# Down granules of the first mixture issued from GpSimd's queue

### What is the reference?

```python
D_MODEL = 1024
SEQ = 256
N_EXPERTS = 8
TOP_K_EXPERTS = 2
D_FF_EXPERT = 7 * D_MODEL // 2

def moe_swiglu(u, w_router, wg, wu, wd):
    bsz, seq, d = u.shape
    xf = u.reshape(bsz * seq, d)
    logits = (xf @ w_router).astype(F32)
    vals, idx = lax.top_k(logits, TOP_K_EXPERTS)
    w = jax.nn.softmax(vals, axis=-1)
    gate = jnp.sum(jax.nn.one_hot(idx, N_EXPERTS, dtype=F32) * w[..., None], axis=1)
    y = jnp.zeros_like(xf)
    for e in range(N_EXPERTS):
        y = y + gate[:, e:e + 1].astype(xf.dtype) * swiglu(xf, wg[e], wu[e], wd[e])
    return y.reshape(bsz, seq, d)
```

### What does the change do?

GpSimd issues the two down granules of every chunk; SP issues the four granules of gate and up. The semaphores that they wait for and raise, the slots and the bytes are as before. GpSimd waits for the slot of the first down granules ahead of `scaled(1)`.

```diff
@@ -2557,7 +2557,37 @@
                 for k in range(KT):
                     pool.tensor_tensor(uT[:, k, :], hT[:, k, :], rstd[:], ALU.mult).then_inc(s_part, 1)
 
+            D1 = mix[0]
+
+            def down_granule(e, c, j):
+
+                w = A["moe_w_down"][bass.ds(e, 1)][:, c, :, SLOT // 2 * j:SLOT // 2 * j + SLOT // 2]
+                dst = ring[:, D1.slots[2], SLOT // 2 * j:SLOT // 2 * j + SLOT // 2]
+                pool.dma_start(dst, w.rearrange("e p n -> p (e n)")).then_inc(D1.land[4 + j], 16)
+
+            held_by = [n for n, _ in stream[:BEFORE_MOE1] if place[n][0] == D1.slots[2]]
+            pool.wait_ge(*freed[held_by[-1]])
+            for j in range(2):
+                down_granule(0, 0, j)
             scaled(1)
+            pool.wait_ge(s_tab, 1)
+            last = pool.value_load(D1.tab[0:1, TABLE:TABLE + 1], min_val=0, max_val=TABLE - 2)
+            with pool.Fori(0, last) as q:
+                e = pool.value_load(D1.tab[0:1, bass.ds(q, 1)], min_val=0, max_val=E1 - 1)
+                for c in range(D1.CH - 1):
+                    for j in range(2):
+                        pool.wait_ge(D1.dn, q * (2 * D1.CH) + (2 * c + j + 1))
+                        down_granule(e, c + 1, j)
+                e = pool.value_load(D1.tab[0:1, bass.ds(q + 1, 1)], min_val=0, max_val=E1 - 1)
+                for j in range(2):
+                    pool.wait_ge(D1.dn, q * (2 * D1.CH) + (2 * D1.CH - 1 + j))
+                    down_granule(e, 0, j)
+            e = pool.value_load(D1.tab[0:1, bass.ds(last, 1)], min_val=0, max_val=E1 - 1)
+            for c in range(D1.CH - 1):
+                for j in range(2):
+                    pool.wait_ge(D1.dn, last * (2 * D1.CH) + (2 * c + j + 1))
+                    down_granule(e, c + 1, j)
+
             M = mix[1]
 
             def expert(w, r):
@@ -2615,7 +2645,7 @@
 
             M = mix[0]
             CH = M.CH
-            for i in range(6):
+            for i in range(4):
                 if i % 2 == 0:
                     sp.wait_ge(*freed[occupant[M.slots[i // 2]]])
                 granule(0, 0, i)
```

### What does the profiler show before the change?

The page is one execution under the profiler, slowest core; times in us unless marked ns, Lnnn a source line. Parts: engine busy times, 40 slices in busy tenths (PEclk is TensorE's granted clock), DMA queues, the critical chain, the costliest instruction groups (busy, mean ns, idle before and its releaser), DMA issues.

```text
span 2035.4 us, 71104 instructions
## 1 busy us (share of the span) xinstructions
PE 1902.1 (93%) x32810; PEld 1675.6 (82%) x32811; DVE 577.4 (28%) x1346; ACT 440.1 (22%) x873; POOL 42.1 (2%) x73
## 2 busy tenths in 40 slices
PE   6979999999999999999999999999999999688798
PEld 4868888888558999999899999999998878566576
DVE  2877733342553201010000101010102353611122
ACT  3351000042663111111110111111112432411112
POOL 0000000000011000000000000000000000100010
PEclk8999999999898999999999999999999999889999
DMA  9618888734574798989999999999997212187995
GB/s 398 269 46 325 340 323 328 283 120 166 208 293 177 290 394 339 390 351 391 422 385 422 389 422 390 422 391 422 386 421 314 83 42 88 53 341 299 429 426 244
DMA packets 68332, 621.66 MB, mean 305 GB/s; under 512 B 7584, under 2 KB 7840, under 8 KB 8480
## 3 DMA queue, kind: packets, MB, share of 16 engines
q1 hardware_dynamic: 62496, 541.65, 66.0%
q0 software_dynamic: 5184, 75.50, 8.9%
q10 hardware_dynamic: 576, 3.42, 0.4%
HBM read 619.50 MB, written 1.05 MB: 305 GB/s over the span
## 4 chain that ended last, share of the span: by engine, by line
PE 70%; DMA 22%; DVE 4%; ACT 2%; issue 1%; SPq 0%; POOLq 0%; DVEq 0%; POOL 0%; ACTq 0%
PE psum L800 25%; DMA ring<-in_moe_w_up 16%; PE psum L574 9%; DMA ring<-in_w_up 5%; PE psum L673 4%; PE psum L690 4%; PE psum L699 4%; PE psum L882 3%; PE psum L786 2%; PE psum L940 2%; PE psum L528 1%; PE psum L1343 1%; PE psum L553 1%; PE psum L859 1%; DMA ring<-in_w_ada.0 1%
## 5 line engine op out<-in xcount | busy, mean ns | idle before, releaser
L800 PE MATMUL psum<-uT,ring 128*64 128x80 f32 (+1 forms) x14336 | 548.0, 237 | 19.9 <-DMA ring<-in_moe_w_up 15.7
L800 PEld LDWEIGHTS psum<-uT,ring 128*64 128x64 f32 x14336 | 528.0, 137 | 36.3 <-DMA ring<-in_moe_w_up 25.1
L800 PE MATMUL psum<-arena,ring 128*64 128x80 f32 (+1 forms) x7168 | 269.7, 236 | 2.3 <-issue 2.3
L800 PEld LDWEIGHTS psum<-arena,ring 128*64 128x64 f32 x7168 | 264.0, 137 | 2.5 <-issue 2.5
L1986 DVE TENSOR_TENSOR arena<-arena,psum 128x288 f32<-128x288 f32 x56 | 25.4, 454 | 698.3 <-PE psum L800 698.3
L1545 ACT ACTIVATE arena<-psum 128x384 f32<-128x384 f32 x56 | 27.5, 490 | 673.0 <-PE psum L800 673.0
L882 PEld LDWEIGHTS psum<-ring,uT 128*32 128x32 f32 x3584 | 104.1, 115 | 40.1 <-DMA ring<-in_w_up 18.5
L882 PE MATMUL psum<-ring,uT 128*32 128x128 f32 x3584 | 110.8, 285 | 27.6 <-DMA ring<-in_w_up 16.0
L1812 DVE SCALAR_TENSOR_TENSOR arena<-ring,cact,arena 128x512 f32<-128x512 f32 x168 | 126.2, 751 | 5.7
L574 PE MATMUL psum<-uT,ring 128*128 128x256 f32 (+1 forms) x496 | 110.8, 384 | 1.8 <-ACT uT L1429 1.8
L574 PEld LDWEIGHTS psum<-uT,ring 128*128 128x128 f32 (+1 forms) x496 | 94.0, 191 | 17.4 <-issue 3.4
(11 more groups left out here) (495 smaller groups left out, 1766.4 us busy)
## 6 DMA issues: line engine op xcount, KB each, us to landing
ring<-in_moe_w_gate SPq DMA_DIRECT2D x112, 1024.0 KB, 11.1
ring<-in_moe_w_up SPq DMA_DIRECT2D x112, 1024.0 KB, 9.9
ring<-in_moe_w_down SPq DMA_DIRECT2D x112, 1024.0 KB, 12.1
ring<-in_w_ada.0 SPq DMA_DIRECT2D x12, 2048.0 KB, 16.6
ring<-in_w_ada.1 SPq DMA_DIRECT2D x12, 2048.0 KB, 14.1
ring<-in_w_ada SPq DMA_DIRECT2D x12, 2048.0 KB, 9.8
ring<-in_w_gate POOLq DMA_DIRECT2D x12, 2048.0 KB, 11.0
ring<-in_w_up POOLq DMA_DIRECT2D x12, 2048.0 KB, 12.0
```

Source lines behind the costliest of these rows:

```text
L800: mm = pe.matmul(out(HD * hc), w[:, c0 + HD * hc:c0 + HD * hc + HD], x, skip_group_check=True, **kw)
```

### How fast was the old version?

| what | before |
|---|---|
| time, median of 3 runs | 2038.64 us (2033.54 to 2043.42) |
| the profiled execution, own time | 2037.02 us |
| its span | 2035.4 us |
| first mixture (matmuls of line 800) | 670.4 to 1554 us |
| PE busy | 93% of the span |
| SP's queue (q1) | 541.65 MB, 66.0% of 16 engines' span |
| GpSimd's queue (q0) | 75.50 MB, 8.9% |
| PE idle at line 800 for moe_w_up, moe_w_gate | 40.8 us, 9.6 us |

### Faster or slower?

Slower: a run takes 0.88% more time than it did.

The change made the kernel slower: 2054.65 us (median of 6 runs, 2047.53 to 2057.59) against 2039.34 us of the kernel before in the same rounds. The ratio is 1.0088, with a 95% interval of 1.0071 to 1.0105, which is 18 us (14 to 21 us); the two medians are 15.3 us apart. The profiled execution took 2055.35 us by itself, with a span of 2053.7 us.

A forecast was written before the change was run, and what follows sets the result against it. From the third tile the first mixture was taken as bound by its weight transfers, 14.92 us a chunk; six bound tiles at 3.7 us add 22 us, less a little for GpSimd's slower start, giving 2057 us, range 2034 to 2069 us.

The forecast's parts named there:

- The stage is bound by the transfers: First mixture, from the third tile: weights bind, 14.92 us a chunk against PE's 13.4 us; the change moves no bytes.
- SyncE's single queue was the order of use: First mixture's weight loads: SyncE was not held up by its waits; issue and service ran gate, up, down.
- Two queues share, and down is carried beside up: Each chunk: down granules are carried before up granules PE needs first; up later by up to 5.0 us, estimated 3.7.
- The price is paid once a tile: Six bound tiles: the shift costs once each, as down granules had ahead are only idle transfer time between tiles.
- The size: Six of eight tiles are bound: 6 x 3.7 = 22 us, from up later by up to two granules, 5.0 us.
- GpSimd's slower start: Deduction in the forecast's sum: 22 us over the bound tiles, less a little for this; no size given.
- at least its share: Second mixture, both queues loading: 2 MB lands in 12.0 us on GpSimd's queue, 17.6 us on SyncE's.
- The way to the other side: Some 30 bound chunks: hidden completion writes cut the period 0.3 us, down not carried ahead: 2028 us; chance of faster 0.12.

### Why was the prediction right?

The forecast was slower, 2057 us, by down granules that get ahead of up granules and cost something once in each bound tile (the third to the eighth tile, whose time is set by the transfers). The kernel took 2054.65 us, against 2039.34 us before.

- The stage is bound by the transfers, and bytes and rate do not change. Right: in mid-tile 426 GB/s before and after, and a chunk takes 14.92 us in both.
- SyncE's single queue was the order of use, so nothing was gained by a second one. Right: PE had waited 40.8 us for up and 9.6 us for gate, each granule being just in time, and never for down.
- Two queues share, and down is carried beside up. Right, and seen in the landings: before, the granules of a chunk landed 2.5 us apart; with the change the second up granule came 4.5 and 4.7 us behind the first in the means of the two traces, and the first down granule 0.5 and 0.3 us behind that. In 3.5 us of such a moment SyncE's queue moved 0.75 MB and GpSimd's 0.71 MB. The Trainium skill, "DMA: Bandwidth & Descriptors", section "Queues, rings and completion order", states that each DMA engine round-robins between the queues that have work. In the bytes that the two queues moved the trace agrees.
- That this costs the time is shown by three changes of the issuer. With down on ScalarE's queue and no GpSimd the kernel is slower too, ratio 1.012, and the first five bound tiles take 556.4 us. With first halves on one queue and second halves on the other, both in the order of use, they took 547.2 us against 553.8 and 557.5 us of the change. With all six granules on GpSimd's queue they took 541.4 us; the kernel before has 545.5 and 536.7 us.
- The price is paid once a tile, as idle transfer time at the seam, where one tile ends and the next begins. Right: the last weights of a tile's first chunk landed 4.2 us after the tile's start before and 1.4 us after it with the change, in both traces of each; then the engines rest until the first gate granule is free, and the next landing comes 7.8 to 7.9 us after the start in all four. At one tile's start the DMA share fell to 0.26 with 49 GB/s, from 0.53 with 172 GB/s before. Five times 2.8 us is 14.2 us, and the first five bound tiles are 14.6 us longer in the mean.
- The size was somewhat too large. The forecast let up come later by up to two granules, 5.0 us, and took 3.7 us a tile, an estimate that no row gave and that is the middle between one and two granules. The landings show one granule: up is 2.0 to 2.2 us late, and the seam costs 2.8 us. In the means of two traces each, the six bound tiles grew from 646.8 to 663.4 us, 16.6 us instead of 22 us. The forecast also did not see that down itself comes late at times: PE waited 21.5 and 14.7 us for it in the two traces. Up took 8.1 us to land and down 9.2 us, so down was not favoured.
- That 2057 us came within 3 us of the measured time is in part luck. 2038.6 us and 22 us make 2060.6 us; the 3.6 us taken off for GpSimd's slower start have no working. And outside the bound tiles, where the forecast had nothing, the four traces differ by 6.7 us in the mean.
- That a 2 MB load of the second mixture lands in 12.0 us on GpSimd's queue and in 17.6 us on SyncE's was read as "at least its share". It was thin support: the engines, the moments and the work behind the two queues differ there. Where the two met with 1 MB loads, the shares were equal; where 2 MB loads on SyncE's queue met 1 MB loads on GpSimd's, with all six granules moved there, SyncE's queue moved 3.34 MB and GpSimd's 1.85 MB in 12 us.
- The way to the other side, a period shorter by 0.3 us because a second queue hides the completion writes, did not come: two periods are 29.83 us.
- GpSimd's own part is small. It issues the first down granule of a chunk 3.0 us after the down matmuls start where SyncE did so after 2.4 us, and one issue takes it 0.53 us instead of 0.33 us. With ScalarE in its place the six tiles took 663.8 us, against 660.4 and 666.3 us.

So the main cause: the only second queue of the mixture holds the granules that are needed last, they get a share of the engines while PE waits for up, PE falls behind by about one granule, 2.8 us, and the transfers rest that much longer at each seam. The six transfer-bound tiles take 663 us instead of 647 us. Left open are why the bound tiles of one kernel differ by 6 to 8 us between traces, and the rest of the span: outside the bound tiles the two traces of before have 1384.6 and 1383.7 us, the two of the change 1393.3 and 1388.5 us. Of the 8.7 us between the first traces 4.1 us lie ahead of the change; that the rest is the change's is not shown.

### What carries over to other kernels?

When the transfers are the bound and one queue already holds them in the order of use, that queue is also a schedule; a second queue adds no rate, and takes the order away. Ask of any load that moves to another queue what it will be carried beside, and what is needed first, also at the ends of a loop: with all six granules issued by GpSimd, SyncE was free to issue the loads of the next stage sooner, and beside them the last down granule took 18.48 us to land. If the issuing work has to be shared, split it so that each queue stays in the order of use: with first and second halves on two queues the six tiles took 654.4 us, 7.6 us over the kernel before where the change has 16.6 us. It is not free, as two granules are still carried side by side.

### What was not expected of the hardware?

A cost that looks like slower loads can sit where no load is waited for: in mid-tile two chunks take 29.8 us as before, and nearly all of the loss is transfer time that lies idle at the seams. The figure that told it best is when the last weights of a tile's first chunk land: 4.2 us after the tile's start with one queue, whichever engine issues, 2.8 us with the halves, and 1.4 us with down on a queue of its own. The alternation of 15.53 and 14.30 us periods with two queues is new; with one queue the stalls come every 14.9 us. And ScalarE's hardware queue as the second one was at least as costly (663.8 us in the six tiles) as GpSimd's (660.4 and 666.3 us), so here the kind of queue made no difference that the traces resolve.
